# Hybrid encoder layer: x loaded as channels by tokens, the mixer norm's inverse root applied behind the products

## The chip, the cores and the metric

One Trainium2 chip; the program runs on all 8 of its cores, each with its own part of the work and no traffic between them. The metric is the device time of the slowest core in microseconds. Engines are named as in the profile: PE (TensorE), DVE (VectorE), ACT (ScalarE), POOL (GpSimd), SP (SyncE, which issues every DMA).

## What is computed

One layer over x (1, 512, 1024) in float32. The parts that matter here:

```python
def rmsnorm(x, g):
    x32 = x.astype(jnp.float32)
    y = x32 * lax.rsqrt(jnp.mean(x32 * x32, axis=-1, keepdims=True) + EPS)
    return (y * g.astype(jnp.float32)).astype(x.dtype)

h = rmsnorm(x, norm_mix_g[l])
aq, ak, av, dq, dk, dv, dz, db, da, mq, gates = _split(h @ w_in[l], IN_SPLITS)
# A: windowed attention on aq, ak, av
# B: gated DeltaNet: qkv = silu(dwconv_centred([dq, dk, dv], conv_w)), 5 taps; q, k L2-normed;
#    beta and g from db, da; one chunked scan per direction (chunks of 64 tokens)
# C: cross-attention of mq into rmsnorm(mem) @ w_kv
# merged = sum_b sigmoid(gate_b) * (y_b @ w_br_b); x += merged @ w_out
# x += W_down(silu(a) * b), [a|b] = depthwise conv3(rmsnorm(x) @ w_up)
```

## The kernel before

**Tiling.** Core n owns 64 tokens and computes with 2 more at their borders (T = 66). The DeltaNet keys and values it needs for all 512 tokens, since it runs every chunk's part of the scan itself. So its x has 548 columns (XW): 70 of its own with the convolution's halo, then 7 pieces of 68 for the other chunks. The normed x is kept transposed, channels on partitions: `hT_hi` and `hT_lo` [128, 8, 548] are its fp32r high part and what is left, and a weight unit (512 KB) is split in the same way into `w_hi` (ACT, L1401) and `w_lo` (DVE, L1695). A product with both is three matmuls per 128 channels: hi x hi, hi x lo, lo x hi.

**The head.** x comes as tokens by channels in five tiles of 128 tokens (`xs`, L746 and L750). A step `("xn", t)` squares and sums a tile on ACT (L1528), takes the root (L1424), inverts it (DVE, L1734) and scales the tile by it and by the broadcast gain `g_mix` (L1816). A step `("x", t)` transposes it on PE (L841, with the identity from the first part of the constants, `ident_in`), casts the result to `hT_hi` (ACT, L1538) and subtracts for `hT_lo` (DVE, L1756). PE begins with `pe.wait_ge(ident_in, 16)` (L1161). `hown` (POOL, L2144) adds the parts up again for the core's own tokens, in fp32, and `hkey` (L2159) copies the columns of the neighbouring tokens.

**The DeltaNet stage.** Eight products `("dn", c)`, c = 0 to 7: 128 key or value channels each, 48 matmuls (L951), output as two PSUM banks of 274 columns. There are four such banks (`g_bank`), so product c + 2 needs those of c. Of each, ACT makes the middle tap of the convolution from PSUM (L1457, 2 x 270 columns), DVE adds the four other taps from PSUM (L1768, 8 operations, the last two free the banks), ACT applies Silu into `dns` (L1438, L1440). Between them stand the steps of the memory norm (`mxn`, L1533, L1822; `mx`, 16 transposes and L1756), the table of the attention bias (`bias_a`) and the splits of the units to come: the high parts have three places, the low part replaces the raw unit in its place (five places).

**Behind it.** `bap` (L914) is the product for alpha and beta, evacuated by ACT to `baT` (L1476 to L1480); the step `baT` transposes that (L1197). Then come `zq` (z and the DeltaNet query of the own tokens, L881 and L885, four column groups of 32 side by side), `nat` (the keys and values back to tokens), `akv`, and a long stretch in which a lane of DeltaNet steps is mixed with the other products.

**What sets the order.** One list, `ORDER`, made by `walk_order()`. Every engine walks through it and does its part of each step, so its queue is that list's order; only semaphores tie the engines. The splits hang on places of the list (`SPLITS`). SP walks it too: a unit's load is issued when the unit five places back has been used.

## Time and profile before

| | |
|---|---|
| time, median of 3 runs | 468.15 us (467.83 to 468.22) |
| the profiled execution: its own time | 467.94 us |
| its span on the slowest core (core 4) | 466.2 us (cores 452.1 to 466.2) |
| PE busy | 410.3 us, 88% |
| DVE busy | 224.6 us, 48% |
| ACT busy | 143.4 us, 31% |
| POOL busy | 71.4 us, 15% |
| DMA | 85.07 MB, mean 182 GB/s |

Busy times are of one execution on core 4, from its first instruction to its last. The device time is the span and some 1.7 us around it. Times in rows count from the start of the span. A matmul's duration overlaps its neighbours', so the pace of a run of them is read from their starts or from the chain. For a DMA "us to landing" counts from its issue.

### The profile page before, as it was taken

How to read it: one execution, taken by the hardware profiler on the slowest of the kernel's cores; microseconds unless marked ns; L12 is line 12 of the kernel's file. 1: busy time of each engine (PE TensorE's matmuls, PEld its weight loads, DVE VectorE, ACT ScalarE, POOL GpSimd, SP SyncE). 2: the span in 40 equal slices, each digit the busy share in tenths (PEclk: the TensorE clock that was granted, in tenths of full speed). 3: DMA queues.
4: the chain of work that ended last, by engine and by line, in shares of the span. 5: the costliest groups of instructions: out<-in, count | busy, mean ns of one | idle time of the engine just before them, and what ended most of it. 6: DMA issues, size and time to landing. Idle time of an engine off the chain costs nothing.

```text
span 466.2 us, 14734 instructions; the slowest of 8 cores (452.1 to 466.2 us)
## 1 busy us (share of the span) xinstructions
PE 410.3 (88%) x6582; PEld 267.5 (57%) x6582; DVE 224.6 (48%) x491; ACT 143.4 (31%) x314; POOL 71.4 (15%) x76
## 2 busy tenths in 40 slices
PE   1579999978798699999999889888798799999996
PEld 1479999438544477776556555547455554444531
DVE  1766896317614587853595652355413110333430
ACT  3734782336442343131232130100003122433420
POOL 0250000022510060143541144000000000000000
PEclk9999999998989799999999999999899989999999
DMA  8983212363144122239241127943699999999921
GB/s 181 328 297 103 92 54 82 128 210 116 47 158 160 48 91 92 93 92 278 102 136 49 53 88 245 373 155 94 219 315 316 355 313 332 331 342 315 380 110 24
DMA packets 23705, 85.07 MB, mean 182 GB/s; under 512 B 2627, under 2 KB 3419, under 8 KB 23515
## 3 DMA queue, kind: packets, MB, share of 16 engines
q1 hardware_dynamic: 23643, 84.14, 54.9%
q8 instruction: 52, 0.85, 0.8%
q14 instruction: 10, 0.08, 0.1%
HBM read 83.85 MB, written 0.27 MB: 180 GB/s over the span
## 4 chain that ended last, share of the span: by engine, by line
PE 73%; DVE 11%; issue 6%; DMA 5%; ACT 4%; SPq 0%; DVEq 0%; ACTq 0%
PE g_bank L881 15%; PE g_bank L951 11%; PE g_bank L885 8%; PE g_bank L961 5%; PE d_bank L1033 4%; PE d_bank L1047 4%; PE g_bank L864 4%; PE g_bank L871 3%; PE d_bank L841 3%; DMA raw<-in_stream 2%; DMA xt<-in_xs 2%; PE g_bank L873 2%; PE d_bank L849 1%; PE d_bank L1110 1%; DVE sc L1946 1%
## 5 line engine op out<-in xcount | busy, mean ns | idle before, releaser
L1047 PEld LDWEIGHTS d_bank<-wx,yx 64*64 64x64 f32 x768 | 25.5, 138 | 23.8 <-issue 22.3
L1047 PE MATMUL d_bank<-wx,yx 64*64 64x64 f32 x768 | 28.9, 225 | 9.3 <-DVE wx L2007 6.7
L1768 DVE SCALAR_TENSOR_TENSOR dnc<-g_bank,par,dnc 128x270 f32<-128x270 f32 x64 | 29.0, 494 | 14.6 <-ACT dnc L1457 13.7
L1695 DVE TENSOR_TENSOR w_lo<-raw,w_hi 128x1024 fp32r<-128x1024 f32 x18 | 23.1, 1288 | 25.8 <-ACT w_hi L1401 25.8
L881 PE MATMUL g_bank<-raw,ho 128*32 128x512 f32 x232 | 32.1, 612 | 2.1 <-DVE dnc L1768 1.1
L1033 PEld LDWEIGHTS d_bank<-yx,nn 64*64 64x64 f32 x800 | 25.4, 134 | 11.7 <-issue 9.6
L2019 DVE TENSOR_TENSOR yx<-yx,d_bank 128x512 f32<-128x512 f32 x24 | 16.5, 686 | 30.2 <-PE d_bank L1051 25.0
L1033 PE MATMUL d_bank<-yx,nn 64*64 64x64 f32 x800 | 28.7, 221 | 0.4 <-DVE yx L2019 0.2
L951 PE MATMUL g_bank<-hT_hi,w_hi 128*128 128x274 f32 x128 | 27.8, 300 | 1.3 <-DVE hT_lo L1756 1.3
L2007 DVE TENSOR_TENSOR wx<-d_bank,cst 128x512 f32<-128x512 f32 x25 | 17.2, 687 | 24.1 <-PE d_bank L1033 24.1
L2094 DVE SCALAR_TENSOR_TENSOR u_c<-d_bank,par,u_c 128x64 f32<-128x64 f32 x44 | 9.5, 277 | 39.7 <-ACT u_c L1669 39.7
L951 PE MATMUL g_bank<-hT_lo,w_hi 128*128 128x274 f32 x128 | 27.6, 297 | 0.0
L951 PE MATMUL g_bank<-hT_hi,w_lo 128*128 128x274 f32 x128 | 27.2, 295 | 0.0
L1051 PE MATMUL d_bank<-yx,wx 64*64 64x64 f32 x640 | 24.5, 226 | 1.5 <-issue 1.5
L1401 ACT CAST w_hi<-raw 128x1024 fp32r<-128x1024 f32 x18 | 18.7, 1046 | 21.9 <-DMA raw<-in_stream 11.5
L841 PE MATMUL d_bank<-cst,xt 128*128 128x128 f32 x40 | 9.8, 426 | 16.7 <-DVE xt L1816 16.7
L951 PEld LDWEIGHTS g_bank<-hT_hi,w_hi 128*128 128x128 f32 x128 | 20.9, 196 | 2.3 <-DVE hT_lo L1756 1.7
L1051 PEld LDWEIGHTS d_bank<-yx,wx 64*64 64x64 f32 x640 | 21.3, 139 | 0.1
L951 PEld LDWEIGHTS g_bank<-hT_lo,w_hi 128*128 128x128 f32 x128 | 21.1, 197 | 0.0
L951 PEld LDWEIGHTS g_bank<-hT_hi,w_lo 128*128 128x128 f32 x128 | 21.0, 195 | 0.0
L885 PE MATMUL g_bank<-raw,he 128*32 128x256 f32 x232 | 18.7, 387 | 0.0
L1669 ACT ACTIVATE u_c<-d_bank,par 128x64 f32<-128x64 f32 x44 | 14.2, 402 | 14.2 <-PE d_bank L852 14.2
(428 smaller groups left out, 838.2 us busy)
## 6 DMA issues: line engine op xcount, KB each, us to landing
raw<-in_stream SPq DMA_DIRECT2D x67, 512.0 KB, 4.5
raw_more<-in_stream SPq DMA_DIRECT2D x29, 512.0 KB, 8.7
raw_late<-in_stream SPq DMA_DIRECT2D x21, 512.0 KB, 10.0
raw_hi<-in_stream SPq DMA_DIRECT2D x18, 512.0 KB, 9.1
raw_chain<-in_stream SPq DMA_DIRECT2D x9, 512.0 KB, 8.8
xt<-in_xs SPq DMA_DIRECT2D x5, 512.0 KB, 11.0
cst<-in_consts SPq DMA_DIRECT2D x1, 1519.5 KB, 18.2
mx<-in_mem SPq DMA_DIRECT2D x1, 1024.0 KB, 7.8
```

Source lines behind the costliest of these rows:

```text
L841: last = nc.tensor.transpose(bank[:, i * rows:(i + 1) * rows], src, perm)
L864: last = mm(bank[OWN * h + q:OWN * h + q + 32, :], act_[:, kt, q:q + 32], w[:, 512 * h:512 * h + 512], start=first, stop=final)
L881: last = mm(bank[OWN * h + q:OWN * h + q + 32, :], own[:, q:q + 32], w[:, 512 * h:512 * h + 512], start=first, stop=final)
L885: last = mm(beside[32 * j:32 * j + 32, 0:256].rearrange("p (g c) -> p g c", g=2), borders, columns[:, j // 2, j % 2], start=first, stop=final)
L951: last = mm(banks[b][:, 0:BANK_W], w[:, k, :], x_[:, kt, b * BANK_W:(b + 1) * BANK_W], start=start, stop=stop)
L961: last = mm(banks[b][:, :], x_[:, kt, b * P:(b + 1) * P], w[:, k, :], start=start, stop=stop)
L1033: last = mm(bank[half_rows[1 - g], h * CHUNK:(h + 1) * CHUNK], nn[half_rows[g], b, h, :], yx[half_rows[g], b, 1, h, :], start=True, stop=True)
L1047: last = mm(banks[0][half_rows[1 - g], cols], yx[r, b, 0, h, :], wx[r, b, h, :], start=True, stop=True)
L1051: last = mm(banks[1][r, cols], wx[r, b, h, :], yx[r, b, 0, h, :], start=True, stop=True)
L1401: copy(hi_of(u), raw_of(u)).then_inc(hi_made, 1)
L1695: v.tensor_tensor(lo_of(u), raw_of(u), hi_of(u).bitcast(F), ALU.subtract).then_inc(lo_made, 1)
L1768: ins = v.scalar_tensor_tensor(y, g_filled(fg + b)[:, j:j + n], param("conv", j * 12 + (c + 4) % 12), y, ALU.mult, ALU.add)
```

## The change

x is laid out on the host as channels by tokens: `xs` is [128, 8 + 8 x 548], eight columns of the gain g and then, per 128 channels, the 548 tokens. It is loaded in four parts of two channel groups each; the first weight unit's load stands behind the first, two more units behind the last, then the first part of the constants and the parameters. `g_mix` and its load are gone.

There are no `xn` and `x` steps. `("xs", t)` makes `hT_hi` = x * g (ACT) and `hT_lo` (DVE), without the norm's root. The squares of x (without g) are made by POOL (groups 0, 1 and 4, 5) and ACT (2, 3 and 6, 7) into `x_sq`. `ssa` sums them over the channels by fp32 products with ones, in four column groups; ACT copies the result to `ss_part`; `ssb` sums the four groups (each of 32 equal rows, hence 1 / (32 D)) into all 128 rows; DVE, ACT (Sqrt) and DVE (reciprocal) make `rs` [128, 548], the inverse root of every token on every partition. `ssk` brings the roots of the tokens of `akv` to partitions (`st_x[:, 0:3]`).

The root is applied behind the products: DVE multiplies each `dn` product by `rs` into the new tile `dnq` in SBUF (two operations, which free the banks), ACT makes the middle tap from `dnq` (one operation of 544 columns instead of two of 270), DVE adds the four other taps from `dnq` (four of 544 instead of eight of 270), and `dnc` has two buffers instead of three. `bap`'s evacuation is a multiplication by `rs` on DVE instead of ACT's copies. `akv`'s evacuation scales by `st_x`. `hown` multiplies by `rs` on POOL behind its sums. The evacuation of product 0 stands at `ssb`, between the second and the last third of product 1. A product in three passes waits for its weights' high part first and for the low part only ahead of the third pass. `bias_a` and the memory norm's steps each stand one or more products later. ACT loads the Sqrt table at the start.

The core of the diff (the removed `xn`, `x` and ACT's `bap` parts are named above; the indentation is shortened):

```diff
-PARTS = {"mkv": 6} | {kind: 2 for kind in OWN_KINDS}
+PARTS = {"dn": 3, "mkv": 6} | {kind: 2 for kind in OWN_KINDS}
...
-    order = [("xn", 0), ("xn", 1), ("x", 0), ("xn", 2), ("x", 1), ("xn", 3), ("x", 2), ("xn", 4), ("x", 3), ("x", 4), ("hown",), ("hkey",)]
-    for c in range(8):
+    one = pieces("dn", 1)
+    order = [("xs", 0), ("xs", 1), ("xs", 2), ("xs", 3)] + pieces("dn", 0) + one[:1] + [("ssa",)] + one[1:2] + [("ssb",), ("hown",), ("hkey",)] + one[2:]
+    for c in range(2, 8):
         order += pieces("dn", c)
-        order += {0: [("bias_a",)], 2: [("mxn", 0)], 3: [("mxn", 1)], 4: [("mx", 0)], 5: [("mx", 1)]}.get(c, [])
+        order += {2: [("ssk",)], 3: [("bias_a",), ("mxn", 0)], 4: [("mxn", 1)], 5: [("mx", 0)], 6: [("mx", 1)]}.get(c, [])
...
-FIRST_SPLITS = [ORDER.index(st) for st in (("x", 3), ("x", 4), ("hkey",))]
+FIRST_SPLITS = [ORDER.index(st) for st in (("xs", 0), ("xs", 3), pieces("dn", 0)[-1])]
...
+def x_of(k):
+    return xt[:, X_AT + XW * k:X_AT + XW * (k + 1)]
+def x_pair(t):
+    return xt[:, X_AT + 2 * XW * t:X_AT + 2 * XW * (t + 1)].rearrange("p (k n) -> p k n", k=2)
...
-sync.dma_start(xt[:, 0, :], W["xs"][0]).then_inc(x_in[0], 16)
-sync.dma_start(g_mix[:], W["norm_mix_g"].to_broadcast([P, D])).then_inc(gmix_in, 16)
-sync.dma_start(cst[:, 0:ident], W["consts"][:, 0:ident]).then_inc(ident_in, 16)
-for t in range(1, XT):
-    sync.dma_start(xt[:, t, :], W["xs"][t]).then_inc(x_in[t], 16)
-sync.dma_start(par[:], W["params"]).then_inc(params_in, 16)
...
-for u in range(done):
+for t in range(X_LOADS):
+    cols = slice(0 if t == 0 else X_AT + 2 * XW * t, X_AT + 2 * XW * (t + 1))
+    sync.dma_start(xt[:, cols], W["xs"][:, cols]).then_inc(x_in[t], 16)
+    if t == 0:
+        load_unit(0)
+for u in (1, 2):
+    load_unit(u)
+sync.dma_start(cst[:, 0:ident], W["consts"][:, 0:ident]).then_inc(ident_in, 16)
+sync.dma_start(par[:], W["params"]).then_inc(params_in, 16)
+for u in range(3, done):
     load_unit(u)
...
+sync.wait_ge(part_hi, KT)
+sync.wait_ge(x_low, KT)
+for j in range(2):
+    fx = D_FIRST[("ssa",)] + j
+    sync.wait_ge(d_free[fx % D_N], fx // D_N + 1)
...
-    pe.wait_ge(lo_made, SPLIT_NTH[u])
+    pe.wait_ge(hi_made, SPLIT_NTH[u])
...
+            if k == 0 and n == 2:
+                pe.wait_ge(lo_made, SPLIT_NTH[u])
+            if key == ("dn", 0) and n == 0:
+                pe.wait_ge(part_hi, kt + 1)
+            if key == ("dn", 0) and n == 1:
+                pe.wait_ge(x_low, kt + 1)
...
-        if key == ("dn", 0):
-            evacuated(D_FIRST[("x", XT - 1)])
-            evacuated(D_FIRST[("x", XT - 1)] + 1)
...
+    elif kind == "ssa":
+        banks = [d_claim(f + b) for b in range(2)]
+        pe.wait_ge(ones_made, 1)
+        pe.wait_ge(x_sq_pool, 2)
+        pe.wait_ge(x_sq_act, 2)
+        for b in range(2):
+            for k in range(KT):
+                g = k % 4
+                last = mm(banks[b][32 * g:32 * g + 32, 0:BANK_W], ones[:, 0:32], x_sq[:, k, b * BANK_W:(b + 1) * BANK_W], start=(k < 4), stop=(k >= 4))
+            last.then_inc(d_full, 1)
+    elif kind == "ssb":
+        for b in range(2):
+            bank = d_claim(f + b)
+            evacuated(D_FIRST[("ssa",)] + b)
+            for q in half_rows:
+                last = mm(bank[q, 0:BANK_W], ones[:, 0:CHUNK], ss_part[:, b * BANK_W:(b + 1) * BANK_W], start=True, stop=True)
+            last.then_inc(d_full, 1)
+    elif kind == "ssk":
+        bank = d_claim(f)
+        pe.wait_ge(rs_made, 1)
+        pe.wait_ge(ident_in, 16)
+        for n, (j, off) in ((0, (6, -1)), (2, (1, 1))):
+            for side in range(2):
+                c0 = piece_column(j + side) + HALO + off
+                mm(bank[CHUNK * side:CHUNK * side + CHUNK, n:n + 1], rs[:, c0:c0 + CHUNK], const("ident", cols=(0, 1)), start=True, stop=True)
+        mm(bank[:, 1:2], rs[:, HALO:HALO + P], const("ident", cols=(0, 1)), start=True, stop=True).then_inc(d_full, 1)
...
 def silu_of(c):
-    fc = G_FIRST[("dn", c)]
-    for b in range(2):
-        act.wait_ge(*g_freed(fc + b))
-    src = dnc[:, c % 3, :]
+    act.wait_ge(dn_conv, c + 1)
+    src = dnc[:, c % 2, :]
     activation(dns[:, c, 0:T], src[:, 0:T], ACT.Silu)
     for first, n in ((1, 3), (4, 4)):
         ins = activation(compact(dns[:, c, :], first, n), runs_of(src, piece_column(first), PIECE, n), ACT.Silu)
...
         if c == 0:
             act.wait_ge(params_in, 16)
         wcol = param("conv", HALO * 12 + (c + 4) % 12)
-        if c >= 3:
-            act.wait_ge(dn_silu, c - 2)
+        if c >= 2:
+            act.wait_ge(dn_silu, c - 1)
         for b in range(2):
-            bank = g_filled(fg + b)
-            activation(dnc[:, c % 3, b * BANK_W:b * BANK_W + CONV_W], bank[:, HALO:HALO + CONV_W], ACT.Identity, scale=wcol).then_inc(tap_made, 1)
+            act.wait_ge(*g_freed(fg + b))
+        activation(dnc[:, c % 2, 0:CONV_W], dnq[:, HALO:HALO + CONV_W], ACT.Identity, scale=wcol).then_inc(tap_made, 1)
...
-    elif kind == "bap":
...
     elif kind == "akv":
         for b in range(3):
-            g_done(copy(akv_n[:, b, :], g_filled(fg + b)[:, 0:2 * ATTN_KV]), fg + b)
+            g_done(activation(akv_n[:, b, :], g_filled(fg + b)[:, 0:2 * ATTN_KV], ACT.Identity, scale=st_x[:, b:b + 1]), fg + b)
...
+act.wait_ge(ones_made, 1)
+activation(st_x[:, 19:20], ones[:, 0:1], ACT.Sqrt)
...
     if kind == "piece":
-        if last_piece(st):
+        if st == pieces("dn", 0)[0]:
+            activation(x_sq[:, 6:8, :], x_pair(3), ACT.Square).then_inc(x_sq_act, 1)
+        if last_piece(st) and a[0] != ("dn", 0):
             product_out(a[0])
-    elif kind == "xn":
+    elif kind == "xs":
         t = a[0]
         act.wait_ge(x_in[t], 16)
-        activation(scr[:], xt[:, t, :], ACT.Square, accum_out=st_x[:, t:t + 1]).then_inc(ss_made, 1)
-        root(st_x[:, t:t + 1])
+        if t == 3:
+            for n in (1,):
+                activation(x_sq[:, 2 * n:2 * n + 2, :], x_pair(n), ACT.Square).then_inc(x_sq_act, 1)
+        for k in (2 * t, 2 * t + 1):
+            activation(hT_hi[:, k, :], x_of(k), ACT.Identity, scale=xt[:, k:k + 1]).then_inc(part_hi, 1)
+    elif kind == "ssa":
+        for b in range(2):
+            free(copy(ss_part[:, b * BANK_W:(b + 1) * BANK_W], filled(f + b)[:, 0:BANK_W]), f + b)
+    elif kind == "ssb":
+        for b in range(2):
+            act.wait_ge(d_free[(f + b) % D_N], (f + b) // D_N + 1)
+        activation(rs[:], rs[:], ACT.Sqrt).then_inc(rs_root, 1)
+        product_out(("dn", 0))
+    elif kind == "ssk":
+        free(copy(st_x[:, 0:3], filled(f)[:, 0:3]), f)
...
-        runs = [(b, dnc[:, c % 3, b * BANK_W:b * BANK_W + CONV_W], CONV_W) for b in range(2)]
-        dve.wait_ge(tap_made, 2 * c + 2)
+        y = dnc[:, c % 2, 0:CONV_W]
+        if c:
+            dve.wait_ge(dn_conv, c)
+        for b in range(2):
+            cols = slice(b * BANK_W, (b + 1) * BANK_W)
+            ins = v.tensor_tensor(dnq[:, cols], g_filled(fg + b)[:, 0:BANK_W], rs[:, cols], ALU.mult)
+            ins.then_inc(g_free[(fg + b) % G_N], 1)
+        dve.wait_ge(tap_made, c + 1)
         for j in (0, 1, 3, 4):
-            for b, y, n in runs:
-                ins = v.scalar_tensor_tensor(y, g_filled(fg + b)[:, j:j + n], param("conv", j * 12 + (c + 4) % 12), y, ALU.mult, ALU.add)
-                if j == 4:
-                    ins.then_inc(g_free[(fg + b) % G_N], 1)
+            ins = v.scalar_tensor_tensor(y, dnq[:, j:j + CONV_W], param("conv", j * 12 + (c + 4) % 12), y, ALU.mult, ALU.add)
             if j < 4:
                 link(ins)
+        ins.then_inc(dn_conv, 1)
+    elif kind == "bap":
+        banks = [g_filled(fg + b) for b in range(2)]
+        dve.wait_ge(pads_zero, 1)
+        v.tensor_tensor(baT[:, 0:P].rearrange("p (h n) -> p h n", h=2), runs_of(banks[0], HALO + 1, 0, 2), runs_of(rs, HALO + 1, 0, 2), ALU.mult)
+        v.tensor_tensor(baT[:, FREE_COL:FREE_COL + 2], banks[0][:, HALO:HALO + T:T - 1], rs[:, HALO:HALO + T:T - 1], ALU.mult)
+        for b, (first, n) in enumerate(((1, 3), (4, 4))):
+            c0 = piece_column(first) + HALO
+            ins = v.tensor_tensor(compact(baT, first, n), runs_of(banks[b], c0 - b * BANK_W, PIECE, n), runs_of(rs, c0, PIECE, n), ALU.mult)
+            ins.then_inc(g_free[(fg + b) % G_N], 1)
...
-            if a[0] == ("dn", 0):
-                dve.wait_ge(params_in, 16)
-            product_out(a[0])
-    elif kind == "xn":
-        t = a[0]
-        dve.wait_ge(ss_made, ROOTS[st] + 1)
-        inverse_root(st_x[:, t:t + 1], D)
-        if t == 0:
-            dve.wait_ge(gmix_in, 16)
-        v.scalar_tensor_tensor(xt[:, t, :], xt[:, t, :], st_x[:, t:t + 1], g_mix[:], ALU.mult, ALU.mult).then_inc(x_scaled, 1)
+            if a[0] != ("dn", 0):
+                product_out(a[0])
+    elif kind == "xs":
+        for k in (2 * a[0], 2 * a[0] + 1):
+            dve.wait_ge(part_hi, k + 1)
+            v.scalar_tensor_tensor(hT_lo[:, k, :], x_of(k), xt[:, k:k + 1], hT_hi[:, k, :].bitcast(F), ALU.mult, ALU.subtract).then_inc(x_low, 1)
+    elif kind == "ssb":
+        for b in range(2):
+            ins = v.tensor_scalar(rs[:, b * BANK_W:(b + 1) * BANK_W], filled(f + b)[:, 0:BANK_W], 1.0 / (32 * D), EPS, ALU.mult, ALU.add)
+            free(ins, f + b)
+        dve.wait_ge(rs_root, 1)
+        v.reciprocal(rs[:], rs[:]).then_inc(rs_made, 1)
+        dve.wait_ge(rs_made, 1)
+        dve.wait_ge(params_in, 16)
+        product_out(("dn", 0))
...
+say(g_.memset(ones[:], 1.0), ones_made)
 g_.memset(dns[:, :, FREE_COL:CW], 0.0)
 say(g_.memset(baT[:, FREE_COL:CW], 0.0), pads_zero)
...
-    if kind == "hown":
+    if kind == "xs" and a[0] in (0, 2):
+        pool.wait_ge(x_in[a[0]], 16)
+        say(g_.tensor_tensor(x_sq[:, 2 * a[0]:2 * a[0] + 2, :], x_pair(a[0]), x_pair(a[0]), ALU.mult), x_sq_pool)
+    elif kind == "hown":
         g_.memset(he[:, :, EDGE_W:EDGE_COLS], 0.0)
...
+        pool.wait_ge(part_hi, KT)
+        pool.wait_ge(x_low, KT)
         hi_, lo_ = hT_hi[:].bitcast(F), hT_lo[:].bitcast(F)
...
+        runs = ((ho, slice(0, OWN), HALO + 1), (he, slice(0, HALO + 1), 0), (he, slice(HALO + 1, EDGE_W), HALO + 1 + OWN))
+        for tile, dst, first in runs:
+            src = slice(first, first + dst.stop - dst.start)
+            ins = g_.tensor_tensor(tile[:, :, dst], hi_[:, :, src], lo_[:, :, src], ALU.add)
+        link(ins)
+        pool.wait_ge(rs_made, 1)
+        for tile, dst, first in runs:
+            scale = rs[:, first:first + dst.stop - dst.start].unsqueeze(1).to_broadcast([P, KT, dst.stop - dst.start])
+            ins = g_.tensor_tensor(tile[:, :, dst], tile[:, :, dst], scale, ALU.mult)
         say(ins, hown_made)
     elif kind == "hkey":
...
+def own_inputs(x, g, core):
+    rows = np.concatenate([rows_of(x, OWN * core - 1 - HALO, OWN_W)] + [rows_of(x, first - HALO, PIECE) for first, _ in places(core)])
+    out = np.zeros((P, X_AT + KT * XW), x.dtype)
+    out[:, :X_AT] = g.reshape(KT, P).T
+    out[:, X_AT:].reshape(P, KT, XW)[:, :, :len(rows)] = rows.T.reshape(KT, P, len(rows)).transpose(1, 0, 2)
```

## Rows read from the trace of the kernel before

**Rows 1.** Chain of waits, core 4, first 92 us: start us, us, what.
```profile
27.82 8.09 PE g_bank L951 x48
...
36.65 24.71 PE g_bank L951 x192
...
87.99 1.27 PE d_bank L1197 x10
```

**Rows 2.** DMA issues by line: count, size, median us from issue to landing.
```profile
g_mix<-in_norm_mix_g SPq DMA_DIRECT2D x1, 512.0 KB, 7.6
...
par<-in_params SPq DMA_DIRECT2D x1, 140.5 KB, 11.6
```

**Rows 3.** Timeline of SP's queue: start us, us, what.
```profile
1.20 0.42 SPq L747 DMA_DIRECT2D g_mix<-in_norm_mix_g  x1
...
6.44 0.71 SPq L751 DMA_DIRECT2D par<-in_params  x1
```

**Rows 4.** Windows of core 4: busy time by engine, clock, DMA share, GB/s.
```profile
0.00:18.00 18.00, 3.91 (x16) 3.14 (x16) 5.76 (x12) 8.41 (x16) 3.03 (x9) 1.00 0.88 233
4.00:8.00 4.00, 0.00 (x0) 0.00 (x0) 0.32 (x2) 2.63 (x4) 0.00 (x0) 1.00 0.94 94
10.00:18.00 8.00, 3.91 (x16) 3.14 (x16) 4.25 (x9) 4.50 (x11) 1.93 (x2) 1.00 0.99 325
```

**Rows 5.** Timeline of PE around bap.
```profile
81.43 0.67 PE L914 MATMUL g_bank<-hT_hi,w_ba 128*32 128x274 f32 x8
...
84.69 0.65 PE L914 MATMUL g_bank<-hT_lo,w_ba 128*32 128x274 f32 x8
86.48 1.06 PE L881 MATMUL g_bank<-raw,ho 128*32 128x512 f32 x8 [1.15 <-DVE dnc L1768]
```

**Rows 6.** DVE by form: busy us, mean ns, idle before and its releaser.
```profile
L1822 DVE SCALAR_TENSOR_TENSOR mx<-mx,st_x,g_mem 128x1024 f32<-128x1024 f32 x2 | 2.6, 1286 | 0.1
...
L2076 DVE RECIPROCAL osq<-osq 128x264 f32<-128x264 f32 x1 | 1.8, 1803 | 0.1
...
L2057 DVE TENSOR_TENSOR vn<-nm,d_bank 128x256 f32<-128x256 f32 x2 | 0.8, 418 | 2.5 <-PE d_bank L1127 2.5
...
L1734 DVE RECIPROCAL st_d<-st_d 128x40 f32<-128x40 f32 x1 | 0.4, 404 | 2.9 <-ACT st_d L1424 2.9
```

**Rows 7.** ACT by form.
```profile
L1438 ACT ACT_TABLE_LOAD x3 | 3.8, 1283 | 0.1
...
L1533 ACT ACTIVATE memsq<-mx 128x1024 f32<-128x1024 f32 x2 | 2.1, 1058 | 0.0
```

**Rows 8.** Timeline of DVE in the DeltaNet stage.
```profile
60.27 1.22 DVE L1695 TENSOR_TENSOR w_lo<-raw,w_hi 128x1024 fp32r<-128x1024 f32 x1
61.40 0.15 DVE L1729 TENSOR_SCALAR st_x<-st_x 128x1 f32<-128x1 f32 x1
...
63.27 3.72 DVE L1768 SCALAR_TENSOR_TENSOR dnc<-g_bank,par,dnc 128x270 f32<-128x270 f32 x8
...
68.04 1.28 DVE L1756 TENSOR_TENSOR memT_lo<-d_bank,memT_hi 128x512 fp32r<-128x512 f32 x2
69.37 3.73 DVE L1768 SCALAR_TENSOR_TENSOR dnc<-g_bank,par,dnc 128x270 f32<-128x270 f32 x8
...
76.38 3.73 DVE L1768 SCALAR_TENSOR_TENSOR dnc<-g_bank,par,dnc 128x270 f32<-128x270 f32 x8 [2.08 <-ACT dnc L1457]
```

**Rows 9.** Timeline of POOL: one hkey copy beside w_lo.
```profile
30.00 1.61 POOL L2159 CAST hkey_hi<-hT_hi 128x512 fp32r<-128x512 f32 x1
...
31.55 0.62 POOL L2159 CAST hkey_hi<-hT_hi 128x512 fp32r<-128x512 f32 x1
```

**Rows 10.** Timeline of DVE at the same time.
```profile
29.50 1.63 DVE L1695 TENSOR_TENSOR w_lo<-raw,w_hi 128x1024 fp32r<-128x1024 f32 x1
```

**Rows 11.** Windows across a gap of PE: PEclk is third from the end.
```profile
102.00:106.00 4.00, 0.52 (x8) 0.49 (x5) 2.63 (x4) 2.20 (x6) 0.00 (x0) 1.00 0.89 311
106.00:110.00 4.00, 4.00 (x25) 4.00 (x24) 3.52 (x7) 3.92 (x6) 0.00 (x0) 0.60 0.28 109
```

86 lines of the change are left out of this document (25 added, 61 removed).

## The prediction

> **What bounds the kernel now.** I read the list of cores first (spans 452.1 to 466.2 us, both dies at clock 0.980, so core 4 speaks for the chip), then the page's busy shares (PE 88%, DVE 48%), which say that TensorE is the bound on average, and then, because the change touches the first 90 us alone, the chain of waits there. It reads [rows 1]: the first DeltaNet product (c = 0) starts at 27.82 and takes 8.09 us; from 36.65 on the 48 matmuls of each product follow each other at 0.128 us (24.71 us for 192); at 87.99 stands baT, the transposes of the alpha/beta columns. From there to 98 PE is busy without a gap, and everything later (zq, akv, the lane, the FFN) has unchanged instructions in an unchanged order. So I forecast one number, the time at which baT starts, and carry its shift to the end.
>
> **The head: when PE may start.** Removed: five squares, roots, scalings, 40 transposes and their evacuations, which held PE until 27.82. Now x needs only a cast (ACT) and a subtraction (DVE) per 128 channels: 8 casts of 548 columns at about 0.7 and 8 subtractions at 0.79 (durations below), done about 3 us behind the last x load. But line 1161 is not in the diff: PE still waits for `ident_in` ahead of its first step, and that load is now eighth in SP's queue, behind 4 loads of x (2.25 MB), 3 weight units (1.57 MB) and its own 0.34 MB: 4.16 MB. What does a load in mid-queue wait for? par was issued at 6.44 and took 11.6, so it landed at 18.0 [rows 2, 3]; with it 3.63 MB were due, and the core had moved 18 x 233 = 4.19 MB [rows 4]: 0.57 MB ran ahead. The rate was 325 GB/s from 10 to 18 us but 94 from 4 to 8 [rows 4], just while the broadcast of g_mix (issued 1.20, landed 8.8 [rows 2, 3]) was under way, which the change removes. From 2 us on at 325 GB/s, 4.16 + 0.57 MB have moved at 16.5; I take **16.3**. Bounds: 14.8 with nothing running ahead, 19.1 if the slow four microseconds stay (4 x 231/325 = 2.8 more). x3 (2.77 MB) is there by 12.3 and its low parts by 16, needed only six microseconds into the product, so x is not what ends last.
>
> **From PE's start to the first root: 20.0 us.** Product 0 as before 8.1 (it starts cold, too); a third of product 1, 16 x 0.128 = 2.05; `ssa`, 16 fp32 products on 32 columns with 274 moving: half of the 32 of bap (each fp32 one stands as two records), which ran from 81.43 to 85.34 [rows 5], so 1.95; a third more of product 1, 2.05; `ssb`, four such on 64 columns, two side by side, 1.0. Sum 15.15. Then nothing but a chain: DVE scales the second bank (0.44, as a 256-column operation of 0.418 [rows 6]), ACT takes the root of 548 (1024 take 1.058 [rows 7], so 0.7), DVE inverts 548 columns. This last is dear: RECIPROCAL takes 0.404 for 40 columns and 1.80 for 264 [rows 6], 6.23 ns a column, so 1.80 + 284 x 0.00623 = **3.57 us**. With hand-overs 4.85, sum 20.0. Product 1 ends 2 us after `ssb`, both bank pairs are then full, and PE stands idle about 3.6 us until DVE has multiplied product 0 by rs. Bounds 18.5 to 21.5.
>
> What moves on SP's queue costs nothing here: memory's load waits for the evacuation of `ssa`, 12.9 after PE's start, at 29.2 instead of 27.8, and is first read behind c = 3, near 58; the weight unit behind bias_a's store is the second of zq, wanted at 90; unit 0's successor is free at 24 and loaded from 29, wanted for a split after 45.
>
> **From there DVE sets the pace.** Before, DVE did per product 8 operations on 270 columns from PSUM (3.73 [rows 8]) and had 2 us to spare (2.08 idle in the last row of [rows 8]). Now, per product:
> - two multiplications of 274 from PSUM by rs, 0.434 each, overlapping by 0.08: 0.79;
> - ACT's middle tap now reads what DVE has just written, so DVE waits for it: 544 columns, 0.72, and two hand-overs: 0.78;
> - four taps of 544 columns from SBUF, each waiting for the one before: the form with a scalar of its own takes 1.286 for 1024 [rows 6], less 480 / 0.96 ns, 0.786, with hand-over 0.816: 3.26.
>
> Sum 4.86 with 0.03 to the next. A weight split beside it (1.22 [rows 8], overlapping at both ends) makes 5.9. The splits lie behind c = 1 to 4 as before. So 4 x 4.86 + 4 x 5.9 = 43.0. The memory norm adds 1.87 each (61.40 to 63.27 [rows 8]), and the second must wait about 1 us more, since ACT now has the Silu table (1.28 [rows 7]), Silu, split, square and Sqrt table to do behind a tap that itself comes late: 4.9 in all. The two low parts of memory add 1.2 each (68.04 to 69.37 [rows 8]): 2.4. bap's evacuation has moved from ACT to DVE, behind the convolution of c = 7: 0.95. Sum **51.2**.
>
> Would PE have kept up? From the first root, six products (36.8), ssk and bias_a (1.2), memory's transposes (1.75), bap (4.2): 44.1. So DVE is the bound by 5 to 7 us, and the freeing of banks (after two operations instead of eight) gains nothing: PE gets each bank pair when DVE comes to it. Bounds of the sum 51.2: 0.64 for a tap (a fixed part near zero) gives 46.5; 0.85 gives 53.2. I hold to 0.786, the row of the same form.
>
> **GpSimd in between.** The adds of `hown` come earlier, but its three multiplications (about 1.7) and the eight copies of `hkey` start with the first root, beside taps that now have both inputs in SBUF. What that does is in the trace: a copy takes 0.62 alone and 1.61 (both [rows 9]) when DVE's w_lo, also with two SBUF inputs, holds it up; w_lo in turn took 1.63 [rows 10] against 1.22 [rows 8]: each waits for the whole of the other. The multiplications and some copies fall under 0.79 + 0.78 where DVE reads PSUM or waits; some five copies come between taps, 0.55 each: **2.8**. Bounds 0.5 and 5.
>
> **The sum.** baT at 16.3 + 20.0 + 51.2 + 2.8 = 90.3 against 87.99 [rows 1]: 2.3 later, although PE began 11.5 earlier. And PE now waits before baT: the first zq unit (1.5 us) can go when c = 7 is multiplied out, then 3.5 us of nothing until taps and bap's evacuation are done. Before, the wait was 1.15 [rows 5] and harmless. A gap of 3.5 us (PE busy 0.52 of the four from 102 on) was followed by a granted clock of 0.60 over 106 to 110 [rows 11], that is, mostly 1.2 instead of 2.4 GHz. The 10 us behind baT are bound by PE, so some 3.5 us at half speed cost **1.75** (0 to 3.5). Later stages start with DMA waits and splits issued by the same steps; that the first pass over a weight unit needs only its high part wins little, because at those places a DVE operation behind the split is what is waited for: 0 (up to 1.5 gained). Total 2.3 + 1.75 = 4.0 on the profiled execution's own 467.94: **472.0 us** (the runs' median, 468.15, lies 0.2 above it).
>
> The Trainium skill, "VectorE: DVE Perf Modes", section "⚠️ The TRN2 errata — SBUF-src ops pay a fixed extra latency per instruction", has 58 + N cycles for an operation from SBUF and 120 + N from PSUM; by that a tap of 544 is 0.63 us, 32 of them 5.1 us less, and the time 466.9. The 1024-column row above, 211 cycles over its columns, speaks against it.
>
> **The rivals.**
> 1. DVE keeps up (faster). If a tap costs 0.52 or less, PE's 44.1 rules, plus 1.5 for zq: baT at 81.9, no long gap, 468 - 6.1 = **461.8**. It decides below 0.52 a tap; at 0.66 the change is level. For it: PSUM reads disappear. Against: the 1.286 row. Chance 7%; the page's middle price, 466.9, another 5%.
> 2. The side costs stay away (faster): constants at 14.8 (1.5 less), GpSimd 0.5 instead of 2.8, no clock loss (1.75 less): 472.0 - 5.5 = 466.5. For it: the 1.15 us gap of before cost nothing. Against: rows 9 to 11. 6%.
> 3. Half of that: within 0.2% of 468. 12%.
> 4. Heavier: the slow start stays (19.1) or lock and clock cost their upper bounds: 476 and more. 13%.
> 5. My forecast, with its own range 469.5 to 475.5: 57%.
>
> **How the numbers follow.** About 0.2% (0.94 us) is what a measurement can tell from none. Faster: 7 + 5 + 6 = 18%. Same: 12%. Slower: 57 + 13 = 70%. The range drops half of rival 1 and the far end of 4: 465 to 477.
>
> **What the profile after would show.** PE's first matmul near 16.3, released by the consts load, with x's low parts long there; RECIPROCAL of 128x548 at 3.6 us and an idle PE beside it; the taps at 0.79 without pause between products on DVE, PE waiting for DVE before c = 5 to 7; copies of hkey and taps taking turns; baT at about 90 behind a gap of 3 to 4 us, a granted clock near 0.5 behind it. I am wrong if PE stays without gaps from c = 2 on, if the first matmul comes by 13, or if the difference of the spans arises behind baT.

## The result and the profile after

| | before | after |
|---|---|---|
| first timing, median | 467.99 us (465.69 to 468.22, 4 runs) | 476.17 us (473.52 to 478.65, 4 runs) |
| ratio after / before, 95% interval | | 1.0185 (1.0119 to 1.0252) |
| second timing, on another occasion | 469.00 us (464.30 to 470.98, 10 runs) | 474.28 us (472.12 to 479.10, 6 runs) |
| ratio, 95% interval | | 1.0131 (1.0070 to 1.0193) |
| the profiled execution | 467.94 us | 473.52 us |
| mean of the eight cores' spans there | 461.5 us | 468.1 us |
| mean granted clock of the eight cores | 0.979 | 0.966 |

Some executions of any kernel come out slower, most of them with one die at a lower clock, and are left out of every median, range and ratio here. The change makes the kernel slower by some 1.3 to 1.9%. The forecast was 472.0 for an execution whose own time came out at 473.52; the direction held, and so did the mechanism up to baT, but four terms of the sum were mis-sized.

The timeline of the changed kernel, core 7 (the slowest), in the order of time, answers to [rows 1, 3, 5, 8, 9]:

```profile
5.16 0.94 SPq L781 DMA_DIRECT2D cst<-in_consts  x1
...
18.60 0.82 PE L972 MATMUL g_bank<-hT_hi,w_hi 128*128 128x274 f32 x2 [18.60 <-DMA cst<-in_consts]
...
29.21 2.06 PE L1202 MATMUL d_bank<-x_sq,ones 128*32 128x274 f32 x32
...
33.41 1.15 PE L1209 MATMUL d_bank<-ss_part,ones 128*64 128x274 f32 x8
...
35.84 3.58 DVE L1876 RECIPROCAL rs<-rs 128x548 f32<-128x548 f32 x1 [0.79 <-ACT rs L1574]
39.45 0.79 DVE L1813 TENSOR_TENSOR dnq<-g_bank,rs 128x274 f32<-128x274 f32 x2
...
40.34 0.49 PE L972 MATMUL g_bank<-hT_hi,w_hi 128*128 128x274 f32 x2 [3.54 <-DVE dnq L1813]
...
41.15 3.96 DVE L1817 SCALAR_TENSOR_TENSOR dnc<-dnq,par,dnc 128x544 f32<-128x544 f32 x4 [0.90 <-ACT dnc L1495]
...
41.30 4.28 POOL L2220 CAST hkey_hi<-hT_hi 128x512 fp32r<-128x512 f32 x4
...
53.29 3.25 DVE L1817 SCALAR_TENSOR_TENSOR dnc<-dnq,par,dnc 128x544 f32<-128x544 f32 x4 [0.90 <-ACT dnc L1495]
56.45 1.22 DVE L1739 TENSOR_TENSOR w_lo<-raw,w_hi 128x1024 fp32r<-128x1024 f32 x1
...
87.27 1.06 PE L896 MATMUL g_bank<-raw,ho 128*32 128x512 f32 x8 [1.14 <-DVE dnq L1813]
...
92.17 2.31 PE L1237 MATMUL d_bank<-cst,baT 128*128 128x32 f32 x10 [3.40 <-DVE baT L1828]
...
98.95 0.66 PE L856 MATMUL d_bank<-cst,dns 128*128 128x128 f32 x4
```

Read it from the brackets. PE's first product waits for the constants, not for x. After the root's sums, the 3.58 us of RECIPROCAL hold DVE, and PE stands for 3.54 us. At the end PE waits 3.40 us for DVE again, this time for bap's evacuation, and the ten matmuls of baT take 2.31 us, where they took 1.27 [rows 1].

The waits of the same core from 39 to 93 us (who waited, for whom: us in total, times, longest) show who paces that stretch:

```profile
DVE dnc L1817 <- ACT dnc L1495: 7.2, 8, 0.9
...
PE g_bank L972 <- DVE dnq L1813: 3.5, 1, 3.5
PE d_bank L1237 <- DVE baT L1828: 3.4, 1, 3.4
...
DVE st_x L1778 <- ACT st_x L1464: 1.5, 2, 1.2
```

DVE waits for ACT's middle tap, 0.90 us at each of the eight products, and 1.5 us in all for ACT's roots of the memory norm; everything else it does back to back.

The windows of core 7 answer to [rows 4, 11]: busy time of PE, PEld, DVE, ACT and POOL, granted clock, DMA share, GB/s:

```profile
0.00:18.00 18.00, 0.00 (x0) 0.00 (x0) 9.93 (x10) 10.06 (x14) 5.70 (x10) 1.00 0.84 245
4.00:8.00 4.00, 0.00 (x0) 0.00 (x0) 1.38 (x1) 1.40 (x2) 2.01 (x1) 1.00 0.87 226
...
88.00:92.00 4.00, 0.77 (x12) 0.16 (x4) 3.89 (x8) 1.40 (x6) 0.00 (x0) 1.00 0.41 131
92.00:96.00 4.00, 3.83 (x18) 2.61 (x22) 0.03 (x1) 0.31 (x2) 0.00 (x0) 0.50 0.00 0
96.00:100.00 4.00, 4.00 (x38) 2.36 (x34) 0.00 (x0) 0.93 (x2) 0.20 (x1) 0.65 0.39 129
```

PE was busy 0.77 of the four microseconds ahead of baT; then the clock is 0.50 (1.2 GHz of 2.4) and 0.65 of full speed in the two windows that follow.

The difference between the kernels can be laid out by milestones, each read as the start of a line's first matmul on each core, then averaged over the eight cores of the profiled execution (us):

| | first product | to DVE's first multiplication by rs | from there to baT | baT starts | baT to akv | akv to mkv | rest to the end of down |
|---|---|---|---|---|---|---|---|
| before | | | | 88.0 | 17.5 | 44.1 | 307.3 |
| after | 18.0 | 20.3 | 52.7 | 91.0 | 20.3 | 43.0 | 309.1 |
| after, second profile | 18.1 | 20.7 | 52.7 | 91.6 | 20.6 | 44.0 | 308.1 |

So of +6.5 us at the end of down (+6.6 in the spans), 3.0 have arisen when baT starts, 2.8 from there to akv, and 0.7 behind it, where single stages differ by a microsecond between profiles of one kernel and by more between cores.

### The profile page after: what moved, and what is told of

It reads as the page before. It is cut to its first block and busy times, and to the rows that moved or that the text cites. A ratio compares the mean times of both kernels' runs of the same rounds, so it can differ in the third digit from the quotient of the medians.

```text
span 471.7 us, 14673 instructions; the slowest of 8 cores (460.6 to 471.7 us)
## 1 busy us (share of the span) xinstructions
PE 408.5 (87%) x6592; PEld 266.9 (57%) x6592; DVE 227.8 (48%) x465; ACT 139.2 (30%) x291; POOL 79.1 (17%) x82
## 5 line engine op out<-in xcount | busy, mean ns | idle before, releaser
L972 PE MATMUL g_bank<-hT_hi,w_hi 128*128 128x274 f32 x128 | 28.7, 308 | 22.1 <-DMA cst<-in_consts 18.6
L1739 DVE TENSOR_TENSOR w_lo<-raw,w_hi 128x1024 fp32r<-128x1024 f32 x18 | 22.2, 1239 | 34.1 <-ACT w_hi L1441 33.9
L1065 PEld LDWEIGHTS d_bank<-wx,yx 64*64 64x64 f32 x768 | 25.3, 135 | 22.0 <-issue 20.5
L972 PEld LDWEIGHTS g_bank<-hT_hi,w_hi 128*128 128x128 f32 x128 | 21.7, 203 | 23.0 <-DMA cst<-in_consts 18.6
L2077 DVE TENSOR_TENSOR yx<-yx,d_bank 128x512 f32<-128x512 f32 x24 | 16.5, 687 | 30.5 <-PE d_bank L1069 24.7
L1051 PE MATMUL d_bank<-yx,nn 64*64 64x64 f32 x800 | 29.7, 225 | 0.9 <-issue 0.6
L1817 DVE SCALAR_TENSOR_TENSOR dnc<-dnq,par,dnc 128x544 f32<-128x544 f32 x32 | 26.3, 823 | 8.0 <-ACT dnc L1495 7.2
L972 PE MATMUL g_bank<-hT_hi,w_lo 128*128 128x274 f32 x128 | 28.2, 303 | 0.0
L972 PEld LDWEIGHTS g_bank<-hT_lo,w_hi 128*128 128x128 f32 x128 | 21.9, 204 | 0.4 <-issue 0.4
L972 PEld LDWEIGHTS g_bank<-hT_hi,w_lo 128*128 128x128 f32 x128 | 21.8, 203 | 0.4 <-issue 0.4
L2267 POOL TENSOR_TENSOR dec<-dec,cst 128x512 f32<-128x512 f32 x5 | 5.5, 1094 | 60.4 <-ACT dec L1679 60.4
```

Of the source, the lines that this page charges most:

```text
L972: last = mm(banks[b][:, 0:BANK_W], w[:, k, :], x_[:, kt, b * BANK_W:(b + 1) * BANK_W], start=start, stop=stop)
L1051: last = mm(bank[half_rows[1 - g], h * CHUNK:(h + 1) * CHUNK], nn[half_rows[g], b, h, :], yx[half_rows[g], b, 1, h, :], start=True, stop=True)
L1065: last = mm(banks[0][half_rows[1 - g], cols], yx[r, b, 0, h, :], wx[r, b, h, :], start=True, stop=True)
L1739: v.tensor_tensor(lo_of(u), raw_of(u), hi_of(u).bitcast(F), ALU.subtract).then_inc(lo_made, 1)
L1817: ins = v.scalar_tensor_tensor(y, dnq[:, j:j + CONV_W], param("conv", j * 12 + (c + 4) % 12), y, ALU.mult, ALU.add)
L2077: free(v.tensor_tensor(yx[:, b, 1], yx[:, b, 1], heads(filled(f)[:, :]), ALU.subtract), f)
```

## The experiments

They all start from the changed kernel. Each table line gives the median, the ratio to the kernel before (its own runs beside it) and the same milestones.

| | median us | ratio (95%) | first product | to first mult. | to baT | baT | baT to akv | akv to mkv |
|---|---|---|---|---|---|---|---|---|
| changed kernel, second timing | 474.28 | 1.0131 (1.0070 to 1.0193) | 18.1 | 20.7 | 52.7 | 91.6 | 20.6 | 44.0 |
| no start wait | 466.05 | 0.9974 (0.9943 to 1.0004) | 8.5 | 22.3 | 52.7 | 83.5 | 20.1 | 43.2 |
| short reciprocal | 469.46 (one run) | | 18.1 | 17.0 | 52.7 | 87.8 | 20.2 | 43.5 |
| bap ahead | 469.00 | 1.0026 (0.9983 to 1.0068) | 18.2 | 20.6 | 49.2 | 88.0 | 17.7 | 44.1 |
| busy gap | 474.80 | 1.0149 (1.0093 to 1.0205) | 18.3 | 20.5 | 52.7 | 91.5 | 17.5 | 44.1 |
| copies on ScalarE | 475.88 | 1.0119 (1.0044 to 1.0193) | 18.1 | 20.6 | 54.5 | 93.2 | 19.1 | 43.7 |
| low parts in shadow | 469.06 | 1.0019 (0.9984 to 1.0054) | 18.0 | 20.8 | 49.6 | 88.3 | 18.5 | 44.3 |
| copies late | 473.12 | 1.0103 (1.0041 to 1.0165) | 18.1 | 20.5 | 51.5 | 90.1 | 20.2 | 44.8 |
| four edits, copies on ScalarE | 459.98 | 0.9810 (0.9766 to 0.9853) | 8.8 | 21.8 | 48.2 | 78.8 | 18.4 | 44.2 |
| three edits | 462.85 | 0.9867 (0.9818 to 0.9916) | 8.8 | 22.3 | 48.0 | 79.1 | 17.8 | 44.2 |
| three edits, zq first | 462.03 | 0.9872 (0.9829 to 0.9915) | 8.8 | 22.2 | 48.4 | 79.4 | 15.5 | 47.8 |
| three edits, copies late | 459.41 | 0.9814 (0.9763 to 0.9864) | 8.7 | 21.9 | 47.9 | 78.5 | 17.9 | 44.1 |

The column "to baT" is the sharpest tool here: in the changed kernel it was 52.7 or 52.8 on every core in both profiles. An edit that moves it by a microsecond shows, where the time of a whole run scatters by some microseconds.

**The wait at the start.** The edit:

```diff
-            pe.wait_ge(ident_in, 16)
             for st in order:
```

> The changed kernel without TensorE's wait for the constants ahead of its first product (the one product that reads them has its own wait). Theory of the forecast: the start is paced by that load alone, so the first product begins when x's first pair is split and the first weight unit is there, near 10 us instead of 18.6, and then goes at the pace of the arriving pairs; the last pair's low part (17.94 in the profile of after) then holds the end of product 0 at 18.5 to 19.5 instead of about 27. VectorE paces from the root on, so the whole gain is kept: the first root at 31 to 32 instead of 39.4 and the time 7 to 8.5 us under the changed kernel, 465.5 to 469 (ratio to the kernel before 0.999 +- 0.005). Rival A (weights or the stream's loads come too late to follow): the gain stops at 0 to 3 us, 473 to 476. Rival B (TensorE, working in short pieces as the pairs arrive, is held at the half clock over product 0): a gain of 4 to 6 us.

The first product now begins at 8.5 in the mean (7.1 to 9.7); on core 7 the timeline has

```profile
7.52 0.83 PE L972 MATMUL g_bank<-hT_hi,w_hi 128*128 128x274 f32 x2 [7.52 <-ACT w_hi L1440]
...
9.40 0.82 PE L972 MATMUL g_bank<-hT_hi,w_lo 128*128 128x274 f32 x2 [0.60 <-DVE w_lo L1738]
```

PE waits for the weights' cast and once for their low part. Of the 9.5 us won at the start 2.0 go again up to the root: five cores wait 0.5 to 0.9 us for the weights' low part and three 0.4 to 0.9 us for x's low parts, 0.7 us in the mean over the eight; the rest stands in breaks between matmuls to which no row gives a cause. 7.5 us are left at baT (83.5 for 91.0), and the ratio falls from between 1.013 and 1.019 to 0.997. The theory holds with the size it gave; this one wait makes the difference between a loss of over 1% and no difference from the kernel before.

**The reciprocal.** `v.reciprocal(rs[:, 0:8], rs[:, 0:8])` in place of all columns:

> The changed kernel with the reciprocal taken over 8 of the 548 columns; the other columns' inverse is left out, all else stands. The reciprocal took 3.58 us there with TensorE and ScalarE waiting behind it. Theory (VectorE is the pacing engine from the root to baT): the 3.5 us come through to baT and to the end, 472 to 473.5 by the median, 3 to 3.5 us under the changed kernel. Rival (TensorE's 44 us of products pace the stretch, VectorE catches up anyway): less than 1 us.

The timeline row is

```profile
33.79 0.20 DVE L1876 RECIPROCAL rs<-rs 128x8 f32<-128x8 f32 x1 [0.79 <-ACT rs L1574]
```

0.20 instead of 3.58; the way to the first multiplication shortens by 3.3 us (17.0 for 20.3), "to baT" stays 52.7, and baT comes 3.2 earlier. It comes through: DVE paces. Its one time, 469.46, lies 4 us under that of the changed kernel's profile and 2.5 under the range expected of a median; a single run tells no more.

**bap's evacuation.** In `product_out` of DVE, between the multiplications and the wait for the tap (and no longer behind the taps):

```diff
+                    if c == 7:
+                        product_out(("bap",))
                     dve.wait_ge(tap_made, c + 1)
```

> The changed kernel with VectorE's evacuation of bap (four instructions, 0.95 us) placed between the two multiplications and the four taps of c = 7, in the time in which VectorE waits for ScalarE's middle tap (0.90 us), instead of behind the taps. Theory: baT no longer waits 3.4 us for it and starts at about 88.8 on the core where it started at 92.2; the natural layouts then wait for the last silu at about 92 and a shorter idle stretch lies there; TensorE's clock is not lowered, or lowered for less; together 3 to 6 us off the changed kernel, 470 to 473 by the median. Rival A (the nat transposes wait for the last silu, whose time does not move, and nothing else counts): 1.1 to 1.5 us off (the evacuation itself leaves VectorE's path, and two pieces are done earlier). Rival B (the half clock comes anyway, behind the natural layouts' wait): about 1.5 to 2 us off with the clock at 0.5 some us later.

The timeline of core 7 shows four instructions where the wait was:

```profile
85.79 0.78 DVE L1813 TENSOR_TENSOR dnq<-g_bank,rs 128x274 f32<-128x274 f32 x2
86.49 0.28 DVE L1826 TENSOR_TENSOR baT<-g_bank,rs 128x128 f32<-128x128 f32 x1
...
87.47 3.25 DVE L1819 SCALAR_TENSOR_TENSOR dnc<-dnq,par,dnc 128x544 f32<-128x544 f32 x4
...
88.26 1.30 PE L1237 MATMUL d_bank<-cst,baT 128*128 128x32 f32 x10
```

The taps no longer wait, baT takes 1.30 instead of 2.31, "to baT" falls by 3.5 and "baT to akv" by 2.6. Most of the 3.5 us is order: what baT reads no longer stands behind a wait of 0.90 and taps of 3.25 us. The interval of the ratio, 0.998 to 1.007, holds 1, the kernel before. The steps are those of the theory, and the median, 469.0, lies a microsecond under its 470 to 473; both rivals would have left "baT to akv" near 20.

**The clock by itself.** Seven more matmuls into baT's own bank while PE waits there anyway:

```diff
+                    for _n in range(7):
+                        mm(bank[0:CHUNK, 0:BANK_W], ones[:, 0:CHUNK], rs[:, 0:BANK_W], start=True, stop=True)
                     pe.wait_ge(pads_zero, 1)
```

> The changed kernel with seven more fp32 products (64 rows by 274 columns, some 0.46 us each at the full clock) on TensorE into baT's own bank, in the 3.4 us in which it waits for VectorE's evacuation ahead of baT; baT then overwrites them. They take no time from the path as long as they end before 92.2. Theory (the idle stretch costs the half clock of the 4 to 8 us behind it): the clock stays at 1.0 behind baT, baT takes 1.3 us instead of 2.3 and the stretch from baT to the akv products is 2 to 3 us shorter; 473 to 474.5 by the median. Rival (the clock falls for another reason, such as the mean activity of a longer stretch, or the path from baT on is set by other engines): no change, 475.5 to 477.

Timeline and, below it, windows of core 7 (columns as above):

```profile
88.08 3.44 PE L1233 MATMUL d_bank<-rs,ones 128*64 128x274 f32 x14
91.55 1.27 PE L1239 MATMUL d_bank<-cst,baT 128*128 128x32 f32 x10
...
95.21 0.66 PE L856 MATMUL d_bank<-cst,dns 128*128 128x128 f32 x4
```

```profile
88.00:92.00 4.00, 3.98 (x23) 2.31 (x19) 3.30 (x8) 0.82 (x3) 0.00 (x0) 1.00 0.47 131
92.00:96.00 4.00, 4.00 (x48) 2.56 (x51) 0.00 (x0) 0.97 (x3) 0.00 (x0) 1.00 0.19 36
```

DVE's work is untouched ("to baT" 52.7), PE computes nothing of use, and yet the clock stays at 1.00 and "baT to akv" is 17.5, to a tenth that of the kernel before. So the 2.8 us there are the half clock alone, and what brought it on was the idle stretch. From baT to mkv it is 61.6, where the changed kernel has 63.3 in one profile and 64.6 in the other, so 1.7 to 3.0 us are left there. From baT to the end of down it is 369.7 in the mean over the cores, for 372.3 and 372.7, but the stages behind akv differ by as much between profiles. In the time of the slowest core no gain is seen: 474.8 where 473 to 474.5 was expected, and the ratio of 1.0149 lies between the two of the changed kernel. That the clock costs 2.8 us at akv is shown; what of it is left in the time of the kernel is not.

**Low parts of the weights in the shadow of the tap.** `splits(place_)` is called for c = 1 to 7 between DVE's multiplications and `dve.wait_ge(tap_made, c + 1)`, and on ACT ahead of the tap, instead of at the end of the step.

> The changed kernel with the low part of the weights (VectorE, 1.22 us, four times in this stretch), and ScalarE's cast ahead of it, moved from behind a product's taps to between VectorE's two multiplications and its taps, where VectorE waits 0.90 us for ScalarE's middle tap. No work is left out. Theory (VectorE paces from the root to baT, so a wait covered there is won): 0.65 to 0.9 us at each of the four, baT 2.6 to 3.6 us earlier in the mean over the cores (88 instead of 91.0), and the median 472.5 to 473.5. Rival A (TensorE paces the stretch): baT moves less than 1 us. Rival B (the cast ahead of the middle tap keeps ScalarE longer than VectorE's low part covers): the wait returns behind the low part and the gain is under 1 us.

DVE's timeline on core 7:

```profile
51.16 0.79 DVE L1816 TENSOR_TENSOR dnq<-g_bank,rs 128x274 f32<-128x274 f32 x2
51.87 1.22 DVE L1742 TENSOR_TENSOR w_lo<-raw,w_hi 128x1024 fp32r<-128x1024 f32 x1
53.01 3.24 DVE L1822 SCALAR_TENSOR_TENSOR dnc<-dnq,par,dnc 128x544 f32<-128x544 f32 x4
```

No wait is left in front of these taps; "to baT" falls by 3.1, as reckoned. It confirms, with nothing removed, that a microsecond off DVE's queue is a microsecond at baT. The median, 469.1, is 3.4 us under the range of the theory, which had left out what a shorter gap does to the clock: "baT to akv" is 18.5, for 20.3 and 20.6. Core 7, timeline and windows:

```profile
88.93 1.50 PE L1237 MATMUL d_bank<-cst,baT 128*128 128x32 f32 x10 [1.42 <-DVE baT L1833]
```

```profile
88.00:92.00 4.00, 3.07 (x26) 1.86 (x26) 0.78 (x4) 1.07 (x4) 0.00 (x0) 0.81 0.43 131
92.00:96.00 4.00, 4.00 (x43) 2.26 (x40) 0.00 (x0) 1.17 (x2) 1.79 (x2) 0.81 0.44 135
96.00:100.00 4.00, 4.00 (x36) 1.91 (x38) 0.00 (x0) 1.70 (x3) 2.37 (x3) 0.81 0.52 137
```

The gap is 1.42 us instead of 3.40, and the clock behind it 0.81 instead of 0.50 and 0.65.

**GpSimd's copies.** Two ways to take them from beside the taps. First by ScalarE, two behind each of c = 1 to 4:

```diff
+                        ins = activation(dst[:, :, n, CHUNK * side:CHUNK * side + CHUNK], src[:].bitcast(F)[:, :, c0:c0 + CHUNK], ACT.Copy)
```

> The changed kernel with the eight copies into hkey_hi and hkey_lo made by ScalarE, two behind each of the products c = 1 to 4, where it is idle 2.3 to 3.5 us per product, instead of by GpSimd beside VectorE's first taps. Theory read from the profile of after: the copies cost VectorE 0.71 us in the taps of c = 0 (3.96 against 3.25), 0.50 in those of c = 1 (3.75) and 0.4 in one low part (1.63 against 1.22), 1.6 us in all; the taps of c = 0 and 1 take 3.25 us and baT starts 1.6 us earlier in the mean over the cores (91.0 before); median 474.5. The forecast's price was 2.8 us: then baT starts 2.8 earlier. Rival (ScalarE's copies delay its middle taps or its casts as much as they free VectorE): no gain, or a loss up to 1 us.

The rival, and more of it. The taps do take 3.25 at c = 0 and 1, but behind them DVE now has

```profile
49.93 1.23 DVE L1746 TENSOR_TENSOR w_lo<-raw,w_hi 128x1024 fp32r<-128x1024 f32 x1 [0.89 <-ACT w_hi L1441]
...
64.40 0.16 DVE L1785 RECIPROCAL st_x<-st_x 128x1 f32<-128x1 f32 x1 [1.21 <-ACT st_x L1464]
```

ACT is idle for 2 to 4 us per product, but not at the right moment: between its tap and the cast that DVE needs next there was no room for 1.15 us of copies. "To baT" is 1.8 us longer than in the changed kernel. Second, on GpSimd as before but behind the last taps:

```diff
                 elif kind == "hkey":
+                    pool.wait_ge(dn_conv, 8)
```

> The changed kernel with the eight hkey copies still on GpSimd, but behind the last taps (a wait for dn_conv at 8), when VectorE has nothing to do; the akv products that read them come some 20 us later. Theory: the taps of c = 0 and c = 1 and one low part are free of the copies (3.25 us instead of 3.96 and 3.75, and 1.22 instead of 1.63), baT starts 1.6 us earlier in the mean over the cores, 89.4 instead of 91.0, and the gap ahead of it stays, and with it the half clock: median 474.5. The forecast's own price of 2.8 us would put baT at 88.2. Rival (the squares of the keys, which GpSimd now begins some us later, hold VectorE's sums and the stretch behind): baT at 89.4 and akv not earlier than 111.3.

"To baT" is 51.5 on every core for 52.7, so the copies cost DVE 1.2 us, not the 2.8 of the forecast and not the 1.6 that I had put together from rows: the w_lo of 1.63 us is in the kernel before [rows 10], while in the changed one it takes 1.22. baT comes at 90.1 in the mean, for an expected 89.4. Alone, the copies go at 0.57 each:

```profile
39.59 3.25 DVE L1817 SCALAR_TENSOR_TENSOR dnc<-dnq,par,dnc 128x544 f32<-128x544 f32 x4 [0.90 <-ACT dnc L1495]
...
88.55 2.29 POOL L2220 CAST hkey_hi<-hT_hi 128x512 fp32r<-128x512 f32 x4 [48.88 <-DVE dnc L1817]
```

against 4.28 for the same four beside the taps: GpSimd is the one that waits more. The Trainium skill, "SBUF — State Buffer", section "🔬 SBUF: two separate sides", says that of a VectorE operation with two SBUF inputs and a GpSimd operation that reads SBUF the one that starts first has the shared ports for its whole length. Both rows agree in kind: 4 taps lengthened by 0.71 us in all, which is little more than one copy, and 4 copies lengthened by 2.0, some 2.5 taps.

**Together.** Start, low parts and bap's evacuation in one kernel, then with the copies in three places:

> All four edits together: no wait for the constants ahead of the first product, the hkey copies on ScalarE, the weights' low parts in the shadow of the middle tap, bap's evacuation ahead of the last taps. The output is the reference's. Theory (the terms add until TensorE's own 45.6 us from the root to baT bound the stretch): 7.5 + 1.6 + 3 + 3 off VectorE's path would put baT at 76 in the mean over the cores, TensorE's own pace holds it at 77 to 78; no idle stretch of over 2 us ahead of baT, 17.5 us from there to akv as in the kernel before, hence akv at 95 and the median 459 to 462 (ratio to before 0.98 to 0.99). Rival (the stream's loads, whose buffers come free at TensorE's pace, hold the akv products): akv at 98 to 100 and 463 to 466.

> The changed kernel with three of the four edits: no wait for the constants ahead of the first product, the weights' low parts in the shadow of the middle tap, bap's evacuation ahead of the last taps; the hkey copies stay on GpSimd. The output is the reference's. The copies on ScalarE alone made baT 2.2 us later, as three casts came late; beside the other edits their cost is not known. Theory (they cost there too): baT at 77 to 78 in the mean over the cores against 78.8 with all four, and the median 458 to 459.5. Rival (the start leaves GpSimd's lock over two products and their low part, 1.6 us on VectorE, and VectorE still paces): baT at 79 to 80.5 and the median 460 to 461.5.

> The three edits (no wait for the constants, low parts in the shadow, bap's evacuation ahead) with this one. The output is the reference's. With three baT was at 79.1 in the mean over the cores, of which the copies hold 0.7 + 0.8 + 0.2 us in the rows of c = 0 and c = 1. Theory: VectorE paces to the end of that stretch, baT at 77.4 and the median 1.7 us under the kernel with three edits, 460 to 461.5. Rival (TensorE's own work from the root on, some 46 to 47 us, is reached): baT at 78.3 to 79, no difference.

All three leave nothing out and beat both kernels, the best at 459.4 to 460.0 us by 1.4 to 2.4% (both intervals) over the kernel before. Of where the copies lie nothing is left: 48.2, 48.0 and 47.9 us "to baT". With three edits and the copies late, core 7 shows why:

```profile
74.75 0.79 DVE L1815 TENSOR_TENSOR dnq<-g_bank,rs 128x274 f32<-128x274 f32 x2
78.59 0.29 DVE L1830 TENSOR_TENSOR baT<-g_bank,rs 128x128 f32<-128x128 f32 x1 [3.06 <-PE g_bank L929]
...
79.69 1.30 PE L1236 MATMUL d_bank<-cst,baT 128*128 128x32 f32 x10
```

Now DVE waits 3.06 us for PE, and PE waits for nobody between the root's multiplication and baT: the bound has gone over to TensorE. It needs 47.9 us, where the expectation had 45.6. The difference stands in the window of core 7 behind the 3.54 us gap that the RECIPROCAL leaves in PE's work; the changed kernel and this one both have it:

```profile
32.00:36.00 4.00, 4.00 (x18) 4.00 (x19) 3.24 (x5) 1.52 (x2) 0.70 (x3) 0.50 0.56 227
```

Two matmuls follow two others there every 0.46 us, at the full clock every 0.25: over the eleven pairs of that stretch an estimated 2.2 us. The changed kernel has the same (clock 0.60 over 40 to 44 on core 7), but there DVE paces and it costs nothing. So the expectation of 77 to 78 for baT was low by about a microsecond with all four edits (78.8), and akv came at 97.2 for an expected 95. The theory of the three-edit run (that the copies cost something there) fell, as did that of the last one; its rival, TensorE's own pace, gave 78.3 to 79 and was met (78.5). The rival of the three-edit run had baT right (79.1, for 79 to 80.5), but not its reason, since the copies cost next to nothing there. The medians of the three, 459.4 to 462.9, differ by less than their intervals allow to tell.

**Further along.** One more, because every profile here, also that of the kernel before, has PE waiting some 3 to 4 us ahead of akv. ACT's cast of the second akv unit is put behind its evacuations of zq:

```diff
+        if NUMBER == U_OF[("akv",), 1]:
+            SPLIT_AT = ORDER.index(pieces("zq")[-1])
```

> The kernel with the three edits, and ScalarE's cast of the second akv weight unit placed behind its evacuations of zq instead of ahead of them. In the profiles so far the akv products wait for zq's banks (core 7 with bap's evacuation ahead: 3.42 us, last for q_n), whose evacuation stands behind a cast that waits for its DMA; this wait is in the kernel before as well. Theory: the evacuations run while that load is under way, the banks are free as soon as the first unit's low part is there, and akv starts 1.5 to 2.2 us after where it did less: baT to akv 15.5 to 16.5 us instead of 17.5 to 18.5, and the median 1 to 2 us under the kernel with three edits. Rival (the second unit is needed so soon behind the first that the products stop for it instead, and akv's end does not move): no change within 0.7 us.

Half of the expectation came: the wait fell to

```profile
94.77 0.36 PE L980 MATMUL g_bank<-w_hi,hkey_hi 128*128 128x256 f32 x1 [1.42 <-ACT q_n L1506]
```

on core 7, "baT to akv" to 15.5 on every core (15.6 on two), 2.3 less; and "akv to mkv" grew from 44.2 to 47.8. The time did not move. Where the gain went stands in the rows of core 1, whose baT starts at 78.8 in both kernels. With three edits:

```profile
108.54 0.28 PE L1374 MATMUL d_bank<-edge,cst 64*64 64x8 f32 x4 [1.62 <-DVE edge L2032]
```

and with this one:

```profile
108.53 0.39 PE L1376 MATMUL d_bank<-edge,cst 64*64 64x8 f32 x4 [5.48 <-DVE edge L2034]
```

PE waits 5.48 us for `edge` instead of 1.62 and goes on at the same time. The way to `edge` on DVE and ACT has not moved: the low part of the second akv unit at 95.5 in both, then reductions, a root that ACT makes behind four table loads, the scaling of `dn_nat`. So these rows have that chain as the bound behind akv; no run shortens it, so it is read and not tested.

**The changed kernel again**, for a narrower interval:

> The changed kernel itself, unaltered, beside the kernel before, for a narrower interval. The milestones of its first profile give +3.0 us at baT, +2.8 from there to akv and +0.7 later, +6.5 us in the mean over the cores, which is a ratio of 1.014; the first four timed runs gave 1.0185 with an interval from 1.0119 to 1.0252. Theory (the milestones are the whole of it): ratio 1.012 to 1.016, median 473.5 to 475.5. Rival (the slowest core loses more than the mean of the cores, as the stages behind the mixer's input vary by core): ratio 1.017 to 1.020, median 476 to 477.5. In both, the stretch from the first multiplication by rs to baT takes 52.7 us on every core, and from baT to akv 20 to 20.5 in the mean.

The ratio 1.0131 agrees with the sum of the milestones (1.014), and both intervals hold 1.0119 to 1.0193.

## The prediction, point by point

- **What bounds before, and one number for the whole (baT's start).** Half right. The loss at baT is there (+3.0 in the mean over the cores, forecast +2.3), but what came behind it cost 3.5 us more where 1.75 was forecast. That is more than half of the difference, and a difference that arises behind baT was one of the forecast's own signs of being wrong; 2.8 of the 3.5 are the half clock, which it did have there. "Everything later" does not have quite the same instructions either: akv's evacuation now scales (1.20 us for 0.92 on core 7).
- **PE's start.** The releaser was right: the constants. The time was low, 16.3 (its own sum gives 16.5) for a mean of 18.0 (17.3 to 18.6), within the bounds. Mis-sized term: the rate. The 325 GB/s of [rows 4] was taken from 2 us on; by 18 us core 7 had moved 18 x 0.245 = 4.41 MB, where the forecast had 4.73 by 16.5. Cost: 1.7 us. With g_mix gone the window from 4 to 8 us has 226 GB/s instead of 94, but still not the full rate. x's last low part was late too: done at 17.94 on core 7, 0.66 us ahead of the first product, where the forecast had 16 and "long there".
- **PE's start to the first root, 20.0.** Measured 20.3 and 20.7; the parts 2.06 for `ssa` (1.95), 1.15 for `ssb` (1.0), 3.58 for the RECIPROCAL (3.57) and 3.54 of idle PE (3.6). That a 548-column reciprocal could be priced from rows of 40 and 264 columns [rows 6] was the best step of the working; the short reciprocal proved that it stands on the path.
- **DVE sets the pace, 51.2.** Measured without the copies: 51.5. A product without a split takes 4.85 (4.86) on core 7: the tap wait is longer, 0.90 for 0.78, and the taps, 3.25 (3.26), overlap at both ends. With a split it takes 5.99 (5.9). Rival 1 (DVE keeps up) is refuted by the low parts in the shadow and by the short reciprocal. TensorE's own pace, 44.1 and 1.5 for zq, was too low: 47.9 where it sets the pace, as the half clock behind the root's gap was not in it, so DVE was the bound by less than was said. By the fixed 58 cycles that the Trainium skill states in "VectorE: DVE Perf Modes", section "⚠️ The TRN2 errata — SBUF-src ops pay a fixed extra latency per instruction", four taps would have been an estimated 2.5 us, and by the about 150 cycles that the same section has as measured, an estimated 2.9; the row of 3.25 decides.
- **GpSimd, 2.8.** The mechanism is there; mis-sized by 1.6: measured 1.2. Five copies were taken to hold a tap each; the taps of two products grew by 0.71 and 0.50 us, about one copy's length each.
- **The sum to baT.** 90.3 forecast; on core 4, for which it was made, 92.2, in the mean 91.0. The errors of start (+1.7), root (+0.3), pace (+0.3) and copies (-1.6) cancel to +0.7 in the mean, which is luck.
- **The half clock, 1.75.** Gap (3.40), place and level (0.50) right; mis-sized by 1.0: it cost 2.8. The forecast let half speed last 3.5 us, from one window at 0.60 [rows 11]; here it was 0.50 and 0.65 in two windows of four. From baT's start to the start of the natural layouts' L856, with the same four groups of matmuls between, it took 6.8 us here (92.17 to 98.95) and 3.7 with the gap filled (91.55 to 95.21).
- **Later stages, 0.** Measured +0.7 in the mean of each profile (352.1 us from akv to the end in both, 351.4 before), with differences by core that no experiment here explains.
- **The total.** Forecast 472.0 for the profiled execution, measured 473.52; medians 476.2 and 474.3. Three terms too small (start 1.7, clock 1.0, later 0.7), one too large (1.6), with root and pace 0.3 each: +6.5 in the mean over the cores for a forecast +4.0. The time of the slowest core rose by 5.6, as another core was the slowest (4 before, 7 after); that made the number better than its terms. The two medians lie on either side of 475.5, the upper end of the forecast's own range. Rival 4 begins at 476, but its conditions did not come: the start was 18.0 and not 19.1, the copies 1.2 of 5, the clock 2.8 of 3.5.

## What to carry to other kernels

When a change clears the way to the start of the work, look at the waits that it leaves in place: one wait for a load that had become eighth in its queue cost 7.5 us at baT, more than the change lost, and the first matmul that reads the load comes behind c = 2. When a change moves work onto an engine that had slack, count its queue over the whole stage, waits for other engines included, and fill those waits with work that is queued behind them; in this kernel two such moves (no instruction removed) gave 3.1 and 3.5 us, the second mostly because it also took the next product's input from behind the taps. And where TensorE paces, look at the clock behind every gap: 3.40 us of gap ahead of baT cost 2.8 us more, and 3.54 us ahead of c = 2 cost an estimated 2 us more as soon as DVE was no longer the bound. Price the slow stretch by the work that is done in it at both levels, not by one window.

## Not expected of the hardware

- The half clock after a 3.40 us gap lasted for some 6.5 us of dense matmuls (baT's ten matmuls took 0.40 us each where the full clock gives 0.28, or 2.31 in all for 1.27) and cost 2.8 us in the mean; with the gap filled by useless fp32 products core 7 kept 1.00, and the stretch to akv took 17.5 us, as before.
- A short gap did not decide the clock by its length alone. With bap's evacuation ahead, core 7 waits 1.10 us before zq, and baT, 1.4 us later, took 1.30. With the low parts in the shadow it waits 1.42 us before baT, and the clock was 0.81 over 88 to 100, while cores 0 and 1, with 1.7 and 1.6 us, had 1.00 there. And in the kernel with all four edits core 4 had PE busy throughout the windows from 68 to 80, and then 0.81, as below. What sets this level no run here shows.

```profile
80.00:84.00 4.00, 4.00 (x41) 2.40 (x40) 2.03 (x3) 1.44 (x5) 0.00 (x0) 0.81 0.57 167
```

- A VectorE and a GpSimd operation that exclude each other divide the loss unevenly: 1.2 us on the taps, some 2.5 us on the eight copies (7.1 us beside the taps, 4.6 alone).
- From the constants' issue at 5.16 to the first matmul took 13.4 us, although the load itself is 0.34 MB: seven loads stood ahead of it in the queue.
